# Router slot tables: 128-column one-hot places made the stationary operand, one accumulation per table

### What is the reference?

```python
g_prob = softmax(t @ w_group + b_group)           # 4 groups, top 1
e_logit = (t @ w_router + b_router)               # 16 experts, 4 of the chosen group
top_p, top_i = lax.top_k(softmax(e_logit_of_group), 2)
top_p = top_p / sum(top_p)
gates = one_hot(group) * one_hot(top_i) * top_p * g_prob_of_group
h = einsum('td,edf->tef', t, w_in);  a, b = split(h, 2)
y = einsum('tef,efd->td', silu(a) * b * gates, w_out)
```

### Which lines change?

The place one-hot becomes the stationary operand (128 columns) and the block columns stream (24 for token and destination, 12 for gate). All ten products of a table accumulate into the final layout, so the ScalarE copies and the turning products go, with their semaphores. The product that carries the totals runs after the rank product and no longer gates VectorE's read of the rank. On VectorE the group maximum and the subtraction ahead of the softmax move behind the one-hots, and the copy of the token table moves ahead of the gate arithmetic.

```diff
@@ TensorE, experts(l)
                 pe.matmul(o[:, 0:NT * NE], route[:, 0, :], new, start=False, stop=False)
-                pe.matmul(o[:, 512:512 + NT * NE], route[:, 1, :], new, start=True, stop=True)
                 pe.wait_ge(s["so_far_ready"], l + 1)
-                close(pe.matmul(o[:, 0:NT * NE], route[:, 1, :], so_far..., start=False, stop=True), key)
+                pe.matmul(o[:, 0:NT * NE], route[:, 1, :], so_far..., start=False, stop=True).then_inc(s["rank_ready"], 1)
+                close(pe.matmul(o[:, 512:512 + NT * NE], route[:, 1, :], new, start=True, stop=True), key)
...
-                def block_sums(v, signal):
+                def block_table(v):
+                    width = (2 - v) * BLOCKS_M
                     for n in range(2 * NT):
-                        q = n % 4
                         if v == 0 and n % NT == 0:
                             pe.wait_ge(s["places_ready"], 2 * l + n // NT + 1)
-                        mm = pe.matmul(o[32 * q:32 * q + 32, 512 * v:512 * v + P], hot_block[:, v, n, :], hot_place[:, n, :],
-                                       start=(n < 4), stop=(n >= 2 * NT - 4), **quarter(q))
-                    mm.then_inc(s[signal], 1)
-                def block_table(v):
-                    n = (2 - v) * BLOCKS_M
-                    return pe.matmul(o[:, 512 * v + 256:512 * v + 256 + n], table_rows[:, v, :], small[:, SELECT:SELECT + n], start=True, stop=True)
-                block_sums(0, "dest_sums")
-                pe.wait_ge(s["dest_rows"], l + 1)
+                        mm = pe.matmul(o[:, 512 * v + 256:512 * v + 256 + width], hot_place[:, n, :], hot_block[:, v, n, 0:width],
+                                       start=(n == 0), stop=(n == 2 * NT - 1))
+                    return mm
                 block_table(0).then_inc(s["dest_table"], 1)
                 pe.wait_ge(s["gates_ready"], l + 1)
-                block_sums(1, "gate_sums")
-                pe.wait_ge(s["gate_rows"], l + 1)
                 close(block_table(1), key)
@@ ScalarE, experts(l)
-                for v, name in enumerate(("dest", "gate")):
-                    act.wait_ge(s[name + "_sums"], l + 1)
-                    copy(table_rows[:, v, :], pair(("table", l))[:, 512 * v:512 * v + P]).then_inc(s[name + "_rows"], 1)
@@ VectorE, router(l)
-                dve.tensor_tensor(flat(sel), flat(picks), const(LIMIT_OF, NE), ALU.mult)
-                gl = L[:, :, 0:4]
-                link(dve.tensor_reduce(rs[:, 0, :], gl, AX.X, ALU.max))
-                dve.tensor_tensor(rA, gl, rs[:, 0, :]..., ALU.subtract).then_inc(s["router_neg"], 1)
+                link(dve.tensor_tensor(flat(sel), flat(picks), const(LIMIT_OF, NE), ALU.mult))
                 link(dve.tensor_reduce(lim, flat(sel), AX.X, ALU.add))
-                full(dve, key)
+                dve.wait_ge(s["rank_ready"], l + 1)
...
+                gl = L[:, :, 0:4]
+                link(dve.tensor_reduce(rs[:, 0, :], gl, AX.X, ALU.max))
+                dve.tensor_tensor(rA, gl, rs[:, 0, :]..., ALU.subtract).then_inc(s["router_neg"], 1)
                 values = L[:, :, 4:20]...
...
+                dve.wait_ge(s["dest_table"], l + 1)
+                dve.tensor_copy(block_tokens[:, 0:BLOCKS_M], tokens).then_inc(s["tokens_ready"], 1)
                 dve.wait_ge(s["router_exp"], 2 * l + 2)
...
-                dve.wait_ge(s["dest_table"], l + 1)
-                dve.tensor_copy(block_tokens[:, 0:BLOCKS_M], tokens).then_inc(s["tokens_ready"], 1)
                 dve.tensor_scalar(slot_dest[:, 0:BLOCKS_M], dests, float(NOWHERE), None, ALU.add)
...
+                full(dve, key)
                 free(dve.tensor_reduce(totals, ...), key)
```

More of the change, by code:

```diff
@@ L525, in decoder_step @@
         hot_block = part(2, 2 * NT, GROUP, at0=at[0])
-        table_rows = part(2, P, at0=at[0] + 4 * NT * GROUP)
         held_rows = part(2, T)
@@ L576, in decoder_step @@
                  "row_neg", "row_probs", "window_zero", "router_neg", "router_exp", "moe_exp",
-                 "moe_done", "picks_ready", "so_far_ready", "places_ready", "dest_sums", "dest_rows", "dest_table", "gates_ready", "gate_sums", "gate_rows", "route_in", "rope_in", "sum_ready", "squares_ready", "queries_full", "query_rows", "lnc_in", "cleared", "held_ready", "root_ready", "centred_ready", "half_out",
+                 "moe_done", "picks_ready", "so_far_ready", "places_ready", "dest_table", "gates_ready", "rank_ready", "route_in", "rope_in", "sum_ready", "squares_ready", "queries_full", "query_rows", "lnc_in", "cleared", "held_ready", "root_ready", "centred_ready", "half_out",
                  "wr_zero", "stores_out", "rows_out",
@@ L1588, in experts @@
                 pe.matmul(o[:, 0:NT * NE], route[:, 0, :], new, start=False, stop=False)
-                pe.matmul(o[:, 512:512 + NT * NE], route[:, 1, :], new, start=True, stop=True)
                 pe.wait_ge(s["so_far_ready"], l + 1)
-                close(pe.matmul(o[:, 0:NT * NE], route[:, 1, :], so_far.rearrange("p t e -> p (t e)"), start=False, stop=True), key)
+                pe.matmul(o[:, 0:NT * NE], route[:, 1, :], so_far.rearrange("p t e -> p (t e)"), start=False, stop=True).then_inc(s["rank_ready"], 1)
+                close(pe.matmul(o[:, 512:512 + NT * NE], route[:, 1, :], new, start=True, stop=True), key)
                 key = ("table", l)
@@ L2988, in router @@
                 link(ins)
-                dve.tensor_tensor(flat(sel), flat(picks), const(LIMIT_OF, NE), ALU.mult)
-                gl = L[:, :, 0:4]
-                link(dve.tensor_reduce(rs[:, 0, :], gl, AX.X, ALU.max))
-                dve.tensor_tensor(rA, gl, rs[:, 0, :].unsqueeze(2).to_broadcast([P, NT, 4]), ALU.subtract).then_inc(s["router_neg"], 1)
+                link(dve.tensor_tensor(flat(sel), flat(picks), const(LIMIT_OF, NE), ALU.mult))
                 link(dve.tensor_reduce(lim, flat(sel), AX.X, ALU.add))
                 key = ("rank", l)
-                full(dve, key)
+                dve.wait_ge(s["rank_ready"], l + 1)
                 first = pair(key)[:, 0:NT * NE].rearrange("p (t e) -> p t e", t=NT)
@@ L3013, in router @@
                                       small[:, IOTA:IOTA + P].unsqueeze(1).to_broadcast([P, NT, P]), ALU.is_equal).then_inc(s["places_ready"], 1)
+                gl = L[:, :, 0:4]
+                link(dve.tensor_reduce(rs[:, 0, :], gl, AX.X, ALU.max))
+                dve.tensor_tensor(rA, gl, rs[:, 0, :].unsqueeze(2).to_broadcast([P, NT, 4]), ALU.subtract).then_inc(s["router_neg"], 1)
                 values = L[:, :, 4:20].unsqueeze(1).to_broadcast([P, 2, NT, NE])
@@ L3018, in router @@
                 dve.tensor_tensor(rs[:, 1, :], best[:, NT:], best[:, 0:NT], ALU.subtract).then_inc(s["router_neg"], 1)
+                tokens, dests = (pair(("table", l))[:, 256 + BLOCKS_M * v:256 + BLOCKS_M * (v + 1)] for v in range(2))
+                dve.wait_ge(s["dest_table"], l + 1)
+                dve.tensor_copy(block_tokens[:, 0:BLOCKS_M], tokens).then_inc(s["tokens_ready"], 1)
                 dve.wait_ge(s["router_exp"], 2 * l + 2)
@@ L3025, in router @@
                 dve.tensor_tensor(hot_block[:, 1, :, 0:BLOCKS_M], hot, chosen(gate_of, BLOCKS_M), ALU.mult).then_inc(s["gates_ready"], 1)
-                tokens, dests = (pair(("table", l))[:, 256 + BLOCKS_M * v:256 + BLOCKS_M * (v + 1)] for v in range(2))
-                dve.wait_ge(s["dest_table"], l + 1)
-                dve.tensor_copy(block_tokens[:, 0:BLOCKS_M], tokens).then_inc(s["tokens_ready"], 1)
                 dve.tensor_scalar(slot_dest[:, 0:BLOCKS_M], dests, float(NOWHERE), None, ALU.add)
```

### What did one profiled run look like?

How to read it: one execution, slowest core, us unless ns; L and a number is a source line. 1 busy time by engine, 2 the same in 40 slices (tenths; PEclk the granted TensorE clock), 3 DMA queues, 4 the chain that set the end, 5 groups by cost and what they waited for, 6 DMA issues and landing times.

```text
span 1042.5 us, 17981 instructions
## 1 busy us (share of the span) xinstructions
PE 978.8 (94%) x7076; PEld 607.1 (58%) x7076; DVE 514.9 (49%) x1079; ACT 354.3 (34%) x884; POOL 244.3 (23%) x291
## 2 busy tenths in 40 slices
PE   7999999999998998899999898999899898999995
PEld 6877787888444856533333656757648565333332
DVE  0246530466748567432232465684268674324227
ACT  3334532120001533233343354554314432334423
POOL 3550000042500011436310015600000015362131
PEclk9999999989999997799999999999999977999998
DMA  9736101072106173889999603432157146999978
GB/s 318 188 108 224 41 1 71 11 203 81 71 0 166 43 282 138 309 322 411 414 417 415 246 21 77 97 109 98 32 171 283 41 141 235 340 411 414 417 247 198
DMA packets 78061, 203.63 MB, mean 195 GB/s; under 512 B 19128, under 2 KB 44384, under 8 KB 68880
## 3 DMA queue, kind: packets, MB, share of 16 engines
q1 hardware_dynamic: 61568, 153.44, 40.2%
q0 software_dynamic: 16400, 48.93, 14.9%
HBM read 184.46 MB, written 25.92 MB: 202 GB/s over the span
## 4 chain that ended last, share of the span: by engine, by line
PE 80%; DVE 11%; ACT 4%; DMA 2%; issue 2%; SPq 0%; POOL 0%; DVEq 0%; POOLq 0%; ACTq 0%
PE PS L1634 16%; PE PS L1432 11%; PE PS L1075 9%; PE PS L1651 8%; PE PS L1179 6%; PE PS L1463 2%; ACT arena L2035 2%; PE PS L1795 2%; PE PS L1622 2%; PE PS L1059 2%; PE PS L1098 2%; PE PS L1887 2%; PE PS L1877 2%; PE PS L1140 1%; PE PS L1880 1%
## 5 line engine op out<-in xcount | busy, mean ns | idle before, releaser
L1634 PE MATMUL PS<-ring,arena 128*32 128x512 f32 x696 | 137.6, 592 | 0.0
L2035 ACT ACTIVATE arena<-PS 32x520 f32<-32x520 f32 (+9 forms) x153 | 75.1, 503 | 183.6 <-PE PS L1075 43.1
L1634 PE MATMUL PS<-arena 128*32 128x512 f32 x600 | 103.3, 592 | 2.0 <-issue 2.0
L1075 PE MATMUL PS<-xT,ring 128*128 128x260 f32 x416 | 95.2, 389 | 4.3 <-DVE arena L2527 3.1
L3115 DVE COPY arena<-PS 128x256 f32<-128x256 f32 x24 | 10.2, 425 | 172.8 <-PE PS L1642 172.8
L1075 PEld LDWEIGHTS PS<-xT,ring 128*128 128x128 f32 x416 | 79.4, 193 | 19.2 <-DVE arena L2527 5.1
L2320 ACT ACTIVATE arena<-PS,lnc 128x128 f32<-128x128 f32 x184 | 66.8, 468 | 36.1 <-PE PS L1622 36.1
L1634 PEld LDWEIGHTS PS<-ring,arena 128*32 128x32 f32 x696 | 37.0, 110 | 54.4 <-issue 49.3
L837 POOL TENSOR_TENSOR rstd<-rstd,small 128x1 f32<-128x1 f32 (+1 forms) x20 | 12.5, 627 | 237.8 <-DVE rstd L2815 237.8
L1651 PE MATMUL PS<-ring,arena 128*32 128x512 f32 x408 | 65.4, 595 | 0.6 <-DVE arena L3115 0.6
L1179 PE MATMUL PS<-ring,xT 128*128 128x256 f32 (+2 forms) x336 | 65.2, 354 | 0.0
(11 more groups left out here) (442 smaller groups left out, 1858.8 us busy)
## 6 DMA issues: line engine op xcount, KB each, us to landing
ring<-in_moe_w_in_dram SPq DMA_DIRECT2D x29, 1024.0 KB, 11.1
arena<-in_moe_w_in_dram SPq DMA_DIRECT2D x25, 1024.0 KB, 10.0
ring<-in_moe_w_out_dram SPq DMA_DIRECT2D x17, 1024.0 KB, 9.6
ring<-in_w_in_even_dram SPq DMA_DIRECT2D x11, 1024.0 KB, 12.6
xT<-in_moe_w_in_dram SPq DMA_DIRECT2D x10, 1024.0 KB, 13.3
arena<-in_moe_w_out_dram SPq DMA_DIRECT2D x9, 1024.0 KB, 13.7
xT<-in_moe_w_out_dram SPq DMA_DIRECT2D x6, 1024.0 KB, 12.8
y_tok<-in_c_zeros_dram POOLq DMA_DIRECT2D x8, 512.0 KB, 10.8
```

The source lines that it names most:

```text
L1075: mm = pe.matmul(o[out_rows, 512 * h:512 * h + HALF], lhs(k), rhs(k)[:, HALF * h:HALF * h + HALF], start=(k == 0), stop=(k == nk - 1))
L1634: mm = pe.matmul(o[group(q), 0:512], xT_[:, k, group(q)], w(q, k), start=(k == 0), stop=(k == KD - 1), **quarter(q))
L2035: return act.activation(dst, src, ACT.Copy)
```

### How long did it take before?

| What | Before |
|---|---|
| Median of 3 runs | 1040.11 us (1039.85 to 1047.33) |
| The profiled execution | 1044.2 us |
| Its span in the trace | 1042.5 us |
| TensorE busy | 978.8 us (94%) |
| VectorE busy | 514.9 us (49%) |
| ScalarE busy | 354.3 us (34%) |
| Share of the last chain: TensorE, VectorE, ScalarE | 80%, 11%, 4% |
| Mean granted TensorE clock | 0.957 |

### What happened to the run time?

The edit cost 0.88% of the run time.

The changed kernel takes 1050.74 us (median of 18 runs, 1045.27 to 1054.87) against 1039.98 us (18 runs, 1035.33 to 1047.33). The ratio is 1.0088, 95% interval 1.0067 to 1.011: slower by about 0.9%, or some 9 us; the medians are 10.8 us apart. A run more than 1.5% above the fastest of its kernel counts as slow and stays out of the ratios; only two runs of the first experiment do, and its median without them is 1045.0 us. In the kernel after, the lines shown have numbers lower by 1 to 20.

The account below looks back on a forecast made before the run. It took TensorE's work between one-hots and first transposes to bound the block loop: 5.3 us later per layer, 10.6 in both, taken as 9.4 for an earlier clock rise, giving 1049.5 us, 8 times in 10 between 1043 and 1053.

Parts of the forecast that it names:

- the first transposes wait for TensorE itself: In each layer's MoE, the first transposes follow the gate table and unread products, so longer TensorE work moves the block loop.
- the gather, though later, stays hidden: Ahead of the block loop in each layer, the gather comes about 1.6 us later but costs no time.
- A token table of 4.5 us with ends 4.7, and a gate table the same: Both table sums on TensorE: 20 passes at 0.225 us, clock 0.50, are 4.5 us, about 4.7 with ends.
- Gates that wait behind the token copy: On VectorE, 1.3 us of gate arithmetic follows the token copy; token table ends near 427.8, gates are ready near 429.3.
- The rank signalled earlier and two small operations moved back: In the router ahead of the token table, these bring the start to about 423.05; one like operation takes 0.17 us.
- An earlier rise of the clock may return a little: TensorE's clock might rise earlier and return a little of the 10.6 us, so 9.4 was taken.
- the sum of 10.6: Unread products ahead of the transposes end 5.3 us later than before in each layer, 10.6 us in both.
- the forecast of 9.4 us: The added time taken for both layers: 10.6 us less a little for an earlier clock rise.
- The way to the other side: Denser loads bring full clock: 0.113 us a pass, both tables 2.3 us, kernel 1038.5 us; no separate chance given.

Follow-up runs that it names:

- the first experiment: The changed kernel with the gate arithmetic put back ahead of the wait for the token table and its copy; median 1046.12 us, ratio 1.0035 to the kernel before.

### Why was the prediction right?

It gave 1049.5 us, between 1043 and 1053, on the ground that two tables of 20 weight loads with 128 columns each would run at half clock on TensorE, straight ahead of the transposes of expert block 0. The measured time is 1050.74 us.

The main cause is those loads. Every table sum went from 1.80 or 1.50 us to 4.46 or 4.44, because a 128-column load took 0.217 us at the granted clock of 0.50 and only 24 or 12 columns stream behind it. Passes with 8-column loads and 20 streaming columns, summed in the same way, took 0.044 us at that clock. From the place one-hots to the first block product the change added 5.26 us in the first layer and 4.62 in the second, 9.88 in all. With the old tables put back and everything else of the change kept, 2.04 of these 9.88 us remained and the kernel took 1042.05 us, beside 1041.84 for the kernel before (ratio 1.003, 1.0001 to 1.006). Issuing the gate table twice added 4.09 and 4.27 us to the same stretch. The Trainium skill (TensorE: Matmul & The Clock Gate, LDWEIGHTS) says that a load's time goes by its columns, columns/1.2 in ns. At full clock the trace comes close to it, 2.31/20 = 0.116 us a pass against 0.107, an estimate by that formula for 128 columns; at half clock it is about twice that, which the page's formula does not have, and the measurement decides.

Point by point:

- That the first transposes wait for TensorE itself: right after the change, but before it only within 0.1 us. In the first layer of the kernel before, the unread products ended at 432.01 us, and the weight load of the first transpose was released by the gather:

```profile
432.10 0.97 PEld L1622 LDWEIGHTS PS<-ident,arena 128*128 128x128 f32 x8 [0.49 <-DMA arena<-x_rows,block_tokens]
```

  So time added to TensorE there counted in full, while time saved there would soon have met the gather.
- That the gather, though later, stays hidden: right. With the gates computed ahead of the token copy, the copy stayed 5.38 us behind the one-hots, yet block 0 started 2.38 us earlier in the first layer.
- A token table of 4.5 us with ends 4.7, and a gate table the same: right, slightly high (4.46 and 4.44).
- Gates that wait behind the token copy: right. TensorE idled 1.49 us for them in each layer, against 1.5 foretold (from 427.8 to 429.3). This idle time belongs to the new order, not to the loads: with the old tables and the new order it stayed. From the one-hots to the unread products the change added 4.80 us in the first layer (2.83 + 1.97). With the new tables and the gates computed ahead of the copy, 3.12 of them remained. With the old tables and the new order 1.00 remained, or about 1.2 at a granted clock of 0.50 (an estimate: a turning product ran at 1.00 in that run and was 0.22 us shorter). So the loads account for 3.1 to 3.6 of the 4.8 us and the order for 1.2 to 1.7. The two cannot be told apart more closely, because a longer token table could have hidden the gate arithmetic if that had not stood behind it.
- The rank signalled earlier and two small operations moved back, about 0.2 us a layer: it did not come in the first layer. From the first reduction of the router to the one-hots it took 5.76 us before and after, since VectorE idled 0.21 us ahead of the operation that reads the rank; what it waited for is not shown. In the second layer 5.76 became 5.58.
- "An earlier rise of the clock may return a little", for which 1.2 us were taken off the sum of 10.6: not seen. In the first layer the rise came later relative to the transposes, which cost 0.35 us more there. The sum came out all the same, partly because each table took some 0.25 us less than the 4.7 us put down for it, 1.0 us over the four. That the forecast of 9.4 us lay so near the 9.88 measured is luck in this term.
- What follows block 0 had no term in the sum. Behind the second layer's first product the trace after is 2.39 us longer, 2.0 of them one wait of TensorE for expert weights. The run with the doubled gate table had 3.4 us of such waits in both layers together, the run with more unread products 1.9, the run with the gates computed first 0.5, and the kernel before and the run with the old tables had none. That the later block 0 causes them is suggested by this and not shown.
- The way to the other side, dense loads that bring the clock to full: it did not happen. TensorE loaded without a break for 8.71 us in the run with the doubled table, at 0.50 throughout. Its price was right, though: with more streaming products ahead, the token table met a granted clock of 1.00 and took 2.31 us.

What the change removed in each layer, two copies and two turning products of about 0.3 and 0.6 us, is smaller than what it added. The form before is the one that the Trainium skill (TensorEngine Tiling (Array Packing), When to Use Tiling) advises when the streaming operand is narrow: swap it to the stationary side and tile the columns. This trace agrees: 1.80 us and 1.50 us with that form against 4.46 and 4.44 without it, copy and turning left out.

### What carries over to other kernels?

A stationary operand is paid by its columns on every pass (0.217 us with 128 columns, 0.044 with 8, both at a granted clock of 0.50), so put the narrow operand there when the other side streams few columns, even if the result then needs a copy and a turn. Price such passes at the clock that the stretch is granted and not at the kernel's mean (0.957 here). It also changes between executions: of ten token tables without added products ahead, seven met 0.50 and three met 0.88 to 0.94. In an in-order engine, a wait that is moved ahead also holds what stands behind it: independent arithmetic belongs in front of the wait, where VectorE idled 2.73 us.

### What did the runs show of the hardware?

TensorE busy without a gap did not by itself bring the clock up: 8.71 us of 128-column loads with 12 streaming columns stayed at 0.50, in both layers. With 20 passes of 256 streaming columns ahead of the token table it stood at 1.00 there, in one execution. Behind that table's 2.31 us of narrow passes and 1.48 us without a matmul, it was at 0.50 in the first layer's gate table and at 0.70 on average in the second's. Since it also stood at 0.88 to 0.94 in three tables with only 6 such passes ahead, what raises it and what lets it fall was not separated.

The price of a pass with a 128-column load follows the clock: 0.116 us at 1.00 (2.31/20) and 0.22 us at 0.50 (4.44/20 and 4.46/20).
